# A mixture-of-experts router whose serial chain is rebuilt: last row tile turned early, block counts in three steps, offsets added by TensorE

### What does this kernel compute?

```python
def hier_moe(x, norm_g, w_rg, w_re, w_gate, w_up, w_down):
    h = rms_norm(x, norm_g).reshape(t, d)
    g_prob = jax.nn.softmax((h @ w_rg).astype(jnp.float32), axis=-1)
    g_idx = jnp.argmax(g_prob, axis=-1)
    g_w = jnp.max(g_prob, axis=-1, keepdims=True)
    e_logits = (h @ w_re).astype(jnp.float32).reshape(t, N_GROUPS, EXPERTS_PER_GROUP)
    e_logits = e_logits[jnp.arange(t), g_idx]
    e_w, e_idx = lax.top_k(jax.nn.softmax(e_logits, axis=-1), TOP_K)
    e_w = e_w / jnp.sum(e_w, axis=-1, keepdims=True)
    weights = g_w * e_w
    ...
    counts = jnp.bincount(flat_e, length=N_EXPERTS)
    padded = ((counts + MOE_BLOCK - 1) // MOE_BLOCK) * MOE_BLOCK
    pstart = jnp.cumsum(padded) - padded
    dest = pstart[se] + jnp.arange(a, dtype=jnp.int32) - start[se]
    ...
    return (jax.nn.silu(xblk @ w_gate[e]) * (xblk @ w_up[e])) @ w_down[e]   # per block of one expert
```

### Which lines change?

The last tile's two halves are turned in banks 0 and 1 instead of 2 and 3, ahead of the logits of tile 2; logits 2 and 3 then follow together. The counts are taken ahead of the places, into one column. Numbers of blocks come from one comparison with multiples of 64.125 and one sum; a third step scales the rows of a triangular constant by them, and TensorE adds the offsets onto the places inside their PSUM bank. Product and sum over experts take both choices at once. The conversions to integers (`nblk`, `dest`) follow the first selection matrix, and TensorE waits for `routed` behind the first gather.

```diff
-        banks.append({"norm": i % 4, "norm2": 2 + i % 2}.get(kind, turn))
+        banks.append({"norm": i % 4, "norm2": i % 2 + 2 * (i < 2 * (NT - 1))}.get(kind, turn))
...
-                        for t in {NT - 2: [0], NT - 1: list(range(1, NT - 1))}.get(i // 2, []):
+                        for t in {NT - 2: [0], NT - 1: [1]}.get(i // 2, []):
                             router_logits(t)
...
-                router_logits(NT - 1).then_inc(rt_full, 1)
+                for t in range(2, NT):
+                    ins = router_logits(t)
+                ins.then_inc(rt_full, 1)
 
                 W(rt_vec, 3, 1)
                 for t in range(NT):
+                    ins = pe.matmul(bank[6][0:NE, 0:1], AA[:, t, :], ones_b[:, 0:1], start=(t == 0), stop=(t == NT - 1))
+                ins.then_inc(rt_full, 1)
+                for t in range(NT):
                     for s in range(t + 1):
-                        ins = pe.matmul(bank[5][:, t * NE:(t + 1) * NE], upper_b if s == t else ones_b,
-                                        AA[:, s, :], start=(s == 0), stop=(s == t))
-                for t in range(NT):
-                    ins = pe.matmul(bank[6][0:NE, 0:P], AA[:, t, :], ones_b, start=(t == 0), stop=(t == NT - 1))
-                ins.then_inc(rt_full, 1)
+                        pe.matmul(bank[5][:, t * NE:(t + 1) * NE], upper_b if s == t else ones_b,
+                                  AA[:, s, :], start=(s == 0 and t == 0), stop=False, skip_group_check=True)
 
                 W(rt_vec, 3, 2)
-                pe.matmul(bank[7][:, 0:NE], nbT, C("upper64", NE), start=True, stop=True)
-                pe.matmul(bank[3][0:1, 0:NE], nbT[:, 0:1], C("ident", NE)[:, 0:NE], start=True, stop=True)\
-                    .then_inc(rt_full, 1)
-                W(routed, 1, 1)
-                pe.sem_inc(passed_pe, 1)
+                pe.matmul(bank[5][:, 0:P].rearrange("p (t e) -> p t e", t=NT), C("ones", NE),
+                          starts[:, None, :].to_broadcast([NE, NT, NE]), start=False, stop=True,
+                          skip_group_check=True).then_inc(rt_full, 1)
+                pe.matmul(bank[3][0:1, 0:NE], nb_col, C("ident", NE)[:, 0:NE], start=True, stop=True)\
+                    .then_inc(nb_full, 1)
...
                 gather()
                 turn_rows()
+                W(routed, 1, 1)
...
                 W(rt_full, 3, 2)
-                link(dv.tensor_copy(cntT, bank[6][0:NE, 0:P]))
-                link(dv.tensor_scalar(nb_col, cntT[:, 0:1], float(BLK), 1.0, ALU.is_gt, ALU.add))
-                for k in range(2, T // BLK):
...
-                dv.sem_inc(rt_vec, 1)
+                link(dv.scalar_tensor_tensor(out=over, in0=C("iota64", NE)[:, 0:T // BLK], scalar=BLK + 1.0 / 8,
+                                             in1=bank[6][0:NE, 0:1].to_broadcast([NE, T // BLK]),
+                                             op0=ALU.mult, op1=ALU.is_le))
+                link(dv.tensor_reduce(nb_col, over, AX, ALU.add))
+                dv.tensor_scalar(starts, C("upper64", NE), nb_col, None, ALU.mult).then_inc(rt_vec, 1)
 
                 W(rt_full, 3, 3)
-                link(dv.tensor_copy(nblk[:, :], bank[3][0:1, 0:NE]))
-                link(dv.tensor_copy(me[:, 0, :], bank[7][:, 0:NE]))
-                link(dv.tensor_tensor(base, bank[5][:, 0:P].rearrange("p (t e) -> p t e", t=NT),
-                                      me[:, 0:1, :].to_broadcast([P, NT, NE]), ALU.add))
-                for k, A in enumerate((A1, A2)):
-                    link(dv.tensor_tensor(tmp, A, base, ALU.mult))
-                    link(dv.tensor_reduce(ahead[:, k, :], tmp, AX, ALU.add))
-                link(dv.tensor_copy(dest[:, :, :], ahead))
-                dv.sem_inc(rt_vec, 1)
-                dv.sem_inc(routed, 1)
+                link(dv.tensor_tensor(at_block, A12, bank[5][:, 0:P].rearrange("p (t e) -> p t e", t=NT)[:, None, :, :]
+                                      .to_broadcast([P, 2, NT, NE]), ALU.mult))
+                link(dv.tensor_reduce(ahead, at_block, AX, ALU.add))
...
                     dv.tensor_tensor(sel, seq[0], seq[1], ALU.add).then_inc(sel_done, 1)
+                    if publish is not None:
+                        publish()
...
-                select(dv.snap(prep))
+                def publish():
+
+                    W(nb_full, 1, 1)
+                    dv.tensor_copy(nblk[:, :], bank[3][0:1, 0:NE]).then_inc(nblk_done, 1)
+                    dv.tensor_copy(dest[:, :, :], ahead).then_inc(rt_vec, 1)
+
+                select(dv.snap(prep), publish)
+                W(nblk_done, 1, 1)
+                W(rt_vec, 3, 3)
+                dv.sem_inc(routed, 1)
```

More of the change, by code:

```diff
@@ L194, in chunk_use @@
     return (ch + 1) // 2
-DVE_LINKS = 289
+DVE_LINKS = 277
 CHUNK_END = [max(n for n, (_, _, c) in enumerate(PLAN) if c == i) + 1 for i in range(NCH)]
@@ L335, in program @@
         gx = ST[:, 160:176].rearrange("p (t e) -> p t e", t=NT)
[L336 to L339, removed]
+        me, tmp, A1, A2 = (ST[:, 176 + 128 * i:304 + 128 * i].rearrange("p (t e) -> p t e", t=NT)
+                           for i in range(4))
+        A12 = ST[:, 432:688].rearrange("p (k t e) -> p k t e", k=2, t=NT)
+        at_block = ST[:, 816:1072].rearrange("p (k t e) -> p k t e", k=2, t=NT)
+        starts = ST[0:NE, 1072:1104]
+        over = ST[0:NE, 1104:1112]
         const_in = sem("const_in")
@@ L401, in program @@
         rt_full = sem("rt_full")
+        nb_full = sem("nb_full")
         rt_vec = sem("rt_vec")
@@ L404, in program @@
         routed = sem("routed")
+        nblk_done = sem("nblk_done")
         sel_done = sem("sel_done")
@@ L837, in _ @@
                 turn_rows()
+                W(routed, 1, 1)
+                pe.sem_inc(passed_pe, 1)
                 with pe.Fori(0, NE // 2) as i:
@@ L1315, in _ @@
                         link(dv.scalar_tensor_tensor(out=me, in0=A, scalar=-2 * BIG, in1=me, op0=ALU.mult, op1=ALU.add))
-                dv.tensor_tensor(AA[:, :, :], A1, A2, ALU.add).then_inc(rt_vec, 1)
+                dv.tensor_tensor(AA[:, :, :], A12[:, 0, :, :], A12[:, 1, :, :], ALU.add).then_inc(rt_vec, 1)
                 link(dv.tensor_tensor(dn, m2, m1, ALU.subtract))
@@ L1323, in _, with select @@
                 W(rt_full, 3, 2)
-                link(dv.tensor_copy(cntT, bank[6][0:NE, 0:P]))
-                link(dv.tensor_scalar(nb_col, cntT[:, 0:1], float(BLK), 1.0, ALU.is_gt, ALU.add))
-                for k in range(2, T // BLK):
[L1327 to L1331, removed]
-                dv.sem_inc(rt_vec, 1)
-                W(rt_full, 3, 3)
-                link(dv.tensor_copy(nblk[:, :], bank[3][0:1, 0:NE]))
-                link(dv.tensor_copy(me[:, 0, :], bank[7][:, 0:NE]))
-                link(dv.tensor_tensor(base, bank[5][:, 0:P].rearrange("p (t e) -> p t e", t=NT),
-                                      me[:, 0:1, :].to_broadcast([P, NT, NE]), ALU.add))
-                for k, A in enumerate((A1, A2)):
-                    link(dv.tensor_tensor(tmp, A, base, ALU.mult))
-                    link(dv.tensor_reduce(ahead[:, k, :], tmp, AX, ALU.add))
-                link(dv.tensor_copy(dest[:, :, :], ahead))
-                dv.sem_inc(rt_vec, 1)
-                dv.sem_inc(routed, 1)
-                def select(q):
+                link(dv.scalar_tensor_tensor(out=over, in0=C("iota64", NE)[:, 0:T // BLK], scalar=BLK + 1.0 / 8,
[3 more added lines that the diff above has]
+                dv.tensor_scalar(starts, C("upper64", NE), nb_col, None, ALU.mult).then_inc(rt_vec, 1)
+                W(rt_full, 3, 3)
+                link(dv.tensor_tensor(at_block, A12, bank[5][:, 0:P].rearrange("p (t e) -> p t e", t=NT)[:, None, :, :]
+                                      .to_broadcast([P, 2, NT, NE]), ALU.mult))
+                link(dv.tensor_reduce(ahead, at_block, AX, ALU.add))
+                def select(q, publish=None):
                     n = q + l
```

### What did one profiled run look like?

One profiled execution on the slowest core, in us unless ns is written; L12 is line 12 of the kernel. 1 busy time (PEld: TensorE's weight loads), 2 busy tenths in 40 slices (PEclk: granted clock), 3 DMA queues, 4 the chain that ended last, 5 costly groups with the idle time before them and its releaser, 6 DMA issues.

```text
span 2297.4 us, 31761 instructions
## 1 busy us (share of the span) xinstructions
PE 2127.7 (93%) x10294; PEld 1229.0 (53%) x10295; DVE 894.5 (39%) x1840; ACT 698.1 (30%) x1189; POOL 110.7 (5%) x195
## 2 busy tenths in 40 slices
PE   6999999999799999999579999999997999999993
PEld 4777677788633333333257776777885333333331
DVE  4685475435511111111247754844454111111112
ACT  3446544232211111111234466431331111111110
POOL 3000000000000000000200000000000000000002
PEclk9999999999899999999879999999997999999997
DMA  8622122225479999999912221221352999999994
GB/s 282 260 74 74 37 74 74 74 98 199 156 308 425 422 421 425 422 421 425 333 51 74 74 74 53 80 90 62 122 195 111 401 424 420 426 422 421 423 424 182
DMA packets 121678, 547.44 MB, mean 238 GB/s; under 512 B 16288, under 2 KB 18528, under 8 KB 105040
## 3 DMA queue, kind: packets, MB, share of 16 engines
q1 hardware_dynamic: 107168, 497.06, 54.1%
q0 software_dynamic: 14176, 49.09, 5.9%
q10 hardware_dynamic: 240, 0.09, 0.0%
HBM read 511.87 MB, written 36.44 MB: 239 GB/s over the span
## 4 chain that ended last, share of the span: by engine, by line
PE 81%; DVE 9%; ACT 5%; issue 4%; DMA 1%; POOL 1%; DVEq 0%; ACTq 0%; POOLq 0%
PE bank L780 33%; PE bank L853 19%; PE bank L823 10%; PE bank L870 10%; PE bank L832 2%; ACT hT L1057 2%; PE bank L681 2%; DVE ring_r L1155 2%; PE bank L692 2%; DVE rr L1145 1%; PE bank L662 1%; DVE rr L1279 1%; PE bank L648 1%; PE bank L637 1%; DMA hT<-results_by_slot,dest 1%
## 5 line engine op out<-in xcount | busy, mean ns | idle before, releaser
L780 PE MATMUL bank<-hT_r,ring_r 128*128 128x512 f32 x1632 | 535.6, 402 | 13.9 <-DVE ring_r L1155 7.8
L780 PEld LDWEIGHTS bank<-hT_r,ring_r 128*128 128x128 f32 x1632 | 310.4, 190 | 96.2 <-DVE ring_r L1155 20.3
L780 PE MATMUL bank<-X_r,ring_r 128*128 128x512 f32 x816 | 321.2, 394 | 0.0
L1155 DVE TENSOR_TENSOR ring_r<-ring,ring_r 128x1024 fp32r<-128x1024 f32 x166 | 202.2, 1224 | 143.7 <-ACT ring_r L928 136.8
L823 PE MATMUL bank<-hn,PT 128*64 128x512 f32 x1056 | 242.2, 601 | 8.4 <-DVE PT L1356 8.4
L1381 DVE TENSOR_TENSOR hT<-hT,bank 128x256 f32<-128x256 f32 x64 | 27.0, 422 | 569.5 <-ACT hT L1066 569.5
L853 PE MATMUL bank<-ring,hT 128*64 128x512 f32 x1024 | 225.3, 593 | 1.9 <-DVE hT L1364 1.9
L853 PE MATMUL bank<-mix,hT 128*64 128x512 f32 x1024 | 225.2, 592 | 0.0
L928 ACT ACTIVATE ring_r<-ring 128x1024 fp32r<-128x1024 f32 x166 | 173.1, 1052 | 57.2 <-PE bank L780 35.0
L780 PEld LDWEIGHTS bank<-X_r,ring_r 128*128 128x128 f32 x816 | 155.6, 191 | 33.8 <-issue 3.4
L823 PEld LDWEIGHTS bank<-hn,PT 128*64 128x64 f32 x1056 | 77.3, 139 | 161.0 <-issue 161.0
(11 more groups left out here) (195 smaller groups left out, 2367.2 us busy)
## 6 DMA issues: line engine op xcount, KB each, us to landing
mix<-in_w_up SPq DMA_DIRECT2D x32, 2048.0 KB, 17.2
mix<-in_w_gate SPq DMA_DIRECT2D x32, 2048.0 KB, 12.6
ring<-in_w_up SPq DMA_DIRECT2D x32, 2048.0 KB, 16.8
ring<-in_w_gate SPq DMA_DIRECT2D x32, 2048.0 KB, 11.8
ring<-in_w_down SPq DMA_DIRECT2D x32, 2048.0 KB, 14.2
mix<-in_w_down SPq DMA_DIRECT2D x32, 2048.0 KB, 15.0
ring<-in_w_in SPq DMA_DIRECT2D x28, 2048.0 KB, 7.9
results_by_slot<-hT POOLq DMA_DIRECT2D x128, 128.0 KB, 6.3
```

The costliest lines, as they stand in the source:

```text
L780: ins = pe.matmul(ps[:, :], stationary, moving, start=first and j == 0, stop=last and j == 2)
L1155: dv.tensor_tensor(w_r, w, hi.bitcast(F32), ALU.subtract).then_inc(lo_done, 1)
```

### How long did it take before?

| | |
|---|---|
| median of 3 runs | 2296.05 us (2295.2 to 2299.52) |
| profiled execution | 2298.93 us, span 2297.4 us |
| TensorE busy | 2127.7 us, 93% of the span |
| VectorE busy | 894.5 us, 39% |
| ScalarE busy | 698.1 us, 30% |
| chain that ended last | PE 81%, DVE 9%, ACT 5%, issue 4%, DMA 1% |
| bytes moved | 547.44 MB, mean 238 GB/s |

### Did it help?

The edit saved 0.73% of the run time.

The changed kernel takes 2281.68 us (median of 4 runs, 2281.42 to 2282.69) against 2297.18 us of the kernel before beside it: ratio 0.9927, 95% interval 0.9915 to 0.9939. In a second set it took 2286.42 us (2282.03 to 2293.89) against 2298.28 us: ratio 0.9933, interval 0.9910 to 0.9955. So it is faster, by 15.5 us in one set of medians and 11.9 us in the other.

A forecast was written before the change was run, and what follows sets the result against it. TensorE bounds the stages around the router, whose serial chain of waits reaches the end; 2.1 us (early turn) plus 3.3 us (counts to gather) make 5.4 per layer, 10.8 in two: 2285.3 us, range 2281.0 to 2289.5.

The forecast's parts named there:

- the early turn: Router, last row tile: transposes in other banks ahead of tile 2's logits save 2.1 us per layer, 3.6 if the clock holds.
- That the router's waits reach the end: Router, once per layer: every microsecond of its serial chain reaches the end, as expert blocks bounded by TensorE simply start earlier.
- The early turn's start: Last row tile's transposes, ready at 607.42, can start at about 607.55 instead of 609.94 and take about 1.1 us.
- The clock during the logits: Logits 2 and 3: clock falling near 610.9 as now, they end near 614.0 instead of 616.05, 2.1 us saved.
- a clock that holds: Logits of the last two tiles: if the clock does not fall there, 3.6 us saved per layer instead of 2.1.
- Counts, block offsets and conversions: Counts copy to first gather: about 3.7 us instead of 6.79 + 0.4, some 3.3 us saved per layer.
- The offsets' matmul: TensorE's matmul for the block offsets, between counts and first gather: costs about 0.55 us at the low clock.
- the counts: Counts first on TensorE let the chain to the first gather start about 0.4 us earlier.
- its case for no change: Clock falls before logits 2: first part gains nothing, gather loses up to 1.2 us per layer, 2292 us; within 0.2%: 0.07.

### Why was the prediction right in kind and too small in size?

The main cause of the gain is a router chain that is shorter by 13.8 us in two layers (65.11 to 51.30 us from the last normalised row tile to the first expert matmul, by the traces; 12.0 us in a second pair of traces), 7.6 us of it from turning the last row tile early (3.93 + 3.67), 6.5 us from fewer steps behind the selection of experts (2 x 3.27), less 0.3 us lost at the first gather. The forecast was 10.8 us, of which the early turn had 4.2 (2 x 2.1): that term was too small by 3.4 us. The measured times give 15.5 us, and 11.9 in the second set.

**That the router's waits reach the end: borne out to a few us.** The chain lies between two stages that TensorE bounds, and what it lost came back in the time: 13.8 us of router and 15.5 us of time in the first set, 12.0 and 11.9 in the second. With the early turn undone and the rest kept, the kernel took 2291.71 us, 5.1 us less than before, where the router of its trace is 4.9 us shorter. Three other kernels gave back less: with TensorE's waits filled in the old order 8.6 us of 12.4, with the new order in the old banks 5.6 of 7.6, with tile 3's logits first 5.6 of 6.9. The medians are of other executions than the traces, so the step is not shown to the microsecond. Part of such a difference lies just behind the chain: in the second trace of the changed kernel the granted clock (the share of TensorE's full clock that its throttle let through) was at 0.50 again from 633 to 635, and the first 32 expert matmuls of layer 0 took 8.78 us instead of 7.09, which the 12.0 us do not count. With tile 3's logits first they took 8.78 us as well.

**The early turn's start: right.** It was forecast to begin 2.2 us behind the start of the tile's normalisation and to take 1.1 us; it began 2.22 us behind it and took 1.06.

**The clock during the logits: the step that failed.** The sum put 2.1 us per layer on the early turn, on the condition that the clock falls in the new order at the moment at which it fell in the old one ("if it falls near 610.9 as now, logits 3 end near 614.0"), and named 3.6 us for a clock that holds. In the first trace it held: the 32 logits records of the last two tiles took 3.66 us at a granted clock of 1.00, where the kernel before had 1.95 + 3.63 us, and the early turn was worth 3.93 us in layer 0 and 3.67 in layer 1. In the second trace it fell shortly before their end; they took 3.94 and 3.90 us, and the early turn was still worth 3.76 and 3.57. (The old fall was misread as well: in the trace of the kernel before the window from 610 to 611 was granted 0.56, which puts it near 610.1.) The mistake was to take the moment of the fall as given, when the change itself removes a wait of TensorE ahead of it. Three kernels bear on it:

- In the old order, with TensorE's two waits (0.97 and 0.69 us) filled by turns of a constant, tile 3's logits took 1.98 us instead of 3.63; the kernel took 2288.23 us, 2291.71 unfilled.
- In the new order but the old banks, the turn waited 0.95 us instead of 0.36, the clock fell to 0.50 while the logits ran, and the same 32 records took 6.01 us; the kernel took 2291.18 us.
- With tile 3's logits ahead of tile 2's, TensorE waited 0.69 us behind the turn; the records took 5.82 us, the kernel 2291.24 us.

Counted from the start of the last tile's normalisation, and estimated from the granted clock of windows of half a us or one, the clock fell after 4.7 to 5.0 us in two traces of the kernel before, after 8.1 and 8.3 us in the first trace of the changed kernel, 6.4 in both layers of the second, and 11.5 us with the waits filled; the logits of the changed kernel end after about 6.8 us. So the fall moves with what TensorE is given to do, but not with that alone: in two executions of the same changed kernel it differs by 1.8 us. That the clock outlasted the logits entirely in the first trace is in part luck. What sets the moment within one execution stays open.

By the kernel with the waits filled, of the 3.93 us in layer 0 the order itself is 1.56 us and the clock 2.37. Levels of 1.00 and 0.50 are 2.4 and 1.2 GHz, and 1.95 and 3.63 us are what one tile's logits take at the two. The Trainium skill, page "TensorE: Matmul & The Clock Gate", section "What's actually happening", says that "the default state is throttled, and activity releases the throttle"; the filled waits agree, 1.98 against 3.63 us. Its section "A second HAM failure mode: psum-queue depth-cycling" tells of a kernel whose TensorE idles briefly and often between groups of matmuls, so that its clock swings between the two levels; the old banks agree as far as one fall per layer goes, 6.01 against 3.66 us behind a wait only 0.6 us longer.

**Counts, block offsets and conversions: right in size, with a slip in the sum.** Forecast 3.3 us; from the sum of both choices to the first compare of the selection it is 6.82 us before and 3.55 after, 3.27 us less in both layers. The terms of the forecast give 3.5 (6.79 + 0.4 - 3.7), not 3.3. The offsets' matmul took 0.79 us where 0.55 was put (a quarter of a turn of 1.80 us, from which it was worked out, is 0.45), and the counts gave 0.33 us where 0.4 was put; the whole chain from the first step on the counts to the gather took 3.85 us where 3.7 was put. That 3.3 was met so closely is in part luck.

**What the sum left out.** From the gather to the first expert matmul it took 7.99 us before and 8.31 after in layer 0 of the first traces, 7.89 and 8.94 in the second ones. The gather starts at the low clock (0.50 from 630 to 634 in the kernel before) and took 5.65 us before, 5.81 and 6.48 after, depending on when the clock came back. The forecast had named this loss, up to 1.2 us per layer, only in its case for no change.

**What the times hold beside the router.** Between two executions of the same changed kernel the rest of the span differed by 10.8 us (2228.5 and 2239.3 us), 1.7 of it in the first expert matmuls of layer 0; mixer windows that ran at a granted clock of 1.00 in one ran at 0.83 in the other. That is the likeliest source of the part of 15.5 us beyond 13.8, and of 11.9 us in the other set; how the single timed runs are made up was not traced and stays open. With the waits filled the router was 12.4 us shorter than before, but the time only 8.6 us; in that trace the rest of the span was 1.9 us longer than before (2234.2 against 2232.3), and the traced execution of the kernel before took 2298.93 us, 2.1 us above the median beside which the kernel was timed.

### What carries over to other kernels?

Where small matmuls with waits between them follow a dense stretch, a granted clock that falls in the old trace is no constant to be copied into the sum for the new order: price both levels, ask which waits of TensorE the change removes or makes, and take more than one trace: the changed kernel kept the clock through its logits in one execution and lost it near their end in another. A bank of PSUM that lets TensorE go on after a shorter wait can be worth far more than the wait: 0.6 us less of waiting per layer was worth 6.3 us of router in two layers, 4.5 by a second trace. To see whether a stretch is short of work or of clock, fill the wait with work that nobody reads and look at the duration of the next real instructions.

### What did the runs show of the hardware?

- The clock fell to 0.50 under work, not only when TensorE had stopped: with the new order in the old banks it fell about 1.0 us into the 32 logits records, with TensorE busy 1.00 of the window from 609 to 610.
- With filler matmuls whose results are never read in TensorE's waits, the clock stayed at 1.00 from 609 to 613, where the same order without them ran at 0.50 (tile 3's logits 1.98 us against 3.63).
- In the mixer, the same window of the same kernel was granted 1.00 in one execution and 0.83 in another. Near its start TensorE was busy for 1.48 us of a stretch of 4 us in both (260 to 264 in the one, 262 to 266 in the other), and the clock fell to 0.50 behind it in the second alone. The time of this kernel was 2282.03 to 2293.89 us within four runs.
